# Gate rows as four column tiles on TensorE, squares of x on ScalarE, and the first low weight parts on VectorE

### Which function is being tuned?

```python
def decoder_layer(x, ...):
    h = rms_norm(x, norm_mix)
    proj = h @ w_in            # 1024 -> fq fk fv ff gq gk gv ga gb gz
    fq, fk, fv, ff, gq, gk, gv, ga, gb, gz = jnp.split(proj, SPLIT_POINTS, axis=-1)
    lf = jax.nn.log_sigmoid(ff + b_forget)             # 8 columns
    qkv_c, new_gdn_ctx = causal_depthwise_conv(jnp.concatenate([gq, gk, gv], -1), gdn_ctx, w_gdn_conv)
    beta = jax.nn.sigmoid(gb)                          # 4 columns
    g = -jnp.exp(gdn_a_log) * jax.nn.softplus(ga + gdn_dt_bias)   # 4 columns
    ...
    x = x + mix @ w_out
    h2 = rms_norm(x, norm_ffn)
    gate, up = jnp.split(h2 @ w_up, 2, axis=-1)
    ...
```

### Which lines change?

The gate rows are no longer split. Their 16 weight columns (padded to 32, and multiplied by the norm weight by VectorE) meet the raw float32 x; the eight tiles of 128 inputs go in turn to four groups of 32 output rows in one bank. ScalarE copies the four partial results out, and one product with a constant 0/1 matrix adds them and spreads them over the 96 rows. The two first units are now computed together, group by group, with the gate products between them. ScalarE squares all of x, where GpSimd did half. VectorE makes the low parts of wide units 1 to 8, those of the second to the eighth whole, each after the taps of the unit two before; GpSimd makes the rest. The first loads come in another order and in smaller pieces, there are 38 warm-up products for 26, the key sums of head 0 follow the first group of the fourth wide unit, and the squares ahead of the dense part are added by GpSimd, so that one product sums them where eight did.

```diff
 R_HI, R_LO = 64, 96
 R_F, R_A, R_B, GROWS = 0, 32, 64, 96
+WG_COLS, WG_TILES = 32, 4
+LOW_DVE = 8
...
-PROJ = [(t, g) for g in range(NG) for t in ("gate", 0)]
-PROJ += [(u, g) for u in range(1, len(TILES)) for g in (range(NG) if u in WIDE_UNITS else range(1))]
+PROJ = [(t, g) for g in range(NG) for t in (0, 1, "gate")]
+PROJ += [(u, g) for u in range(2, len(TILES)) for g in (range(NG) if u in WIDE_UNITS else range(1))]
...
+X_PIECES = (((0, 2), (2, 4), (4, 6), (6, KC)), ((0, 4), (4, KC)), ((0, KC),))
+WARM_UP = 38
...
-KEY_SUMS_AFTER = {("gq", 1): (0,), ("gz", 0): (2,), ("gz", 2): (3,)}
+KEY_SUMS_AFTER = {("gz", 0): (2,), ("gz", 2): (3,)}
...
+    for first in range(0, P, WG_COLS):
+        for col, n, row in ((0, FH, R_F), (0, FH, R_F + FH), (FH, GH, R_A), (FH + GH, GH, R_A + GH), (FH + GH, GH, R_B)):
+            for i in range(n):
+                c[first + col + i, CONST["gate_rows"].start + row + i] = 1.0
...
-        wg_hi, wg_lo = wg_parts[:, 0], wg_parts[:, 1]
+        wg = wg_parts[:, 0, :, 0:WG_COLS].bitcast(F32)
...
+        gate_part = kv_gdn[:, 5, 0:WIDE]
...
         def wait_low(eng, wi):
-            eng.wait_ge(S["w_lo_ready"] if wi else S["w_lo_first"], wi or 2)
+            if wi < LOW_DVE:
+                eng.wait_ge(S["w_lo_first"], wi + 2)
+            else:
+                eng.wait_ge(S["w_lo_ready"], wi - LOW_DVE + 1)
...
             sp.dma_start(wg_raw, t["wg"]).then_inc(S["wg_in"], 16)
-            load_x(0)
-            for u in range(UNITS):
+            load_x(0, 0)
+            sp.dma_start(slot(0)[:, 0:KC // 2], t["units"][0][:, 0:KC // 2]).then_inc(S["unit_half_in"], 16)
+            load_x(0, 1)
+            sp.dma_start(slot(0)[:, KC // 2:], t["units"][0][:, KC // 2:]).then_inc(unit_in[0], 16)
+            load_x(0, 2)
+            load_x(0, 3)
+            sp.dma_start(slot(1), t["units"][1]).then_inc(unit_in[1], 16)
+            load_x(1, 0)
+            sp.dma_start(consts[:], t["consts"]).then_inc(S["consts_in"], 16)
+            load_x(1, 1)
+            load_x(2, 0)
+            for u in range(2, UNITS):
...
+                if u == 2:
+                    sp.dma_start(h_own, t["x_own"]).then_inc(S["own_in"], 16)
...
@@ -548,13 +563,6 @@
                 pool.wait_ge(S["w_hi_ready"], wi + 2)
                 pool.tensor_tensor(w_lo[:, wi % 2], slot(WIDE_UNITS[wi]), w_hi[:, wi % 2].bitcast(F32), ALU.subtract).then_inc(S["w_lo_ready"], 1)
-            for g in range(NG):
-                if g == NG - 1:
-                    low_parts(1)
-                pool.wait_ge(x_in_sem[g][-1], 16)
-                if g:
-                    pool.wait_ge(S["x_summed"], g)
-                pool.tensor_tensor(x_sq[:, SQ_ACT:], x_in[g][:, SQ_ACT:], x_in[g][:, SQ_ACT:], ALU.mult).then_inc(S["x_sq_pool"], 1)
...
             for wi in range(2, len(WIDE_UNITS)):
-                low_parts(wi)
+                if wi >= LOW_DVE:
+                    low_parts(wi)
...
+            for pair in range(KC // 2):
+                pool.wait_ge(S["mid_squared"], 2 * pair + 2)
+                pool.tensor_tensor(x_sq2[:, 2 * pair], x_sq2[:, 2 * pair], x_sq2[:, 2 * pair + 1], ALU.add)
+                pool.drain()
+                if pair:
+                    ins = pool.tensor_tensor(x_sq2[:, 0], x_sq2[:, 0], x_sq2[:, 2 * pair], ALU.add)
+                    pool.drain()
+            ins.then_inc(S["mid_added"], 1)
...
-                if key == "gate" or key in WIDE_UNITS:
-                    if key == "gate":
-                        pe.wait_ge(S["wg_lo_ready"], 1)
...
+                if key in WIDE_UNITS:
+                    wi = WIDE_UNITS.index(key)
+                    if wi:
+                        wait_low(pe, wi)
+                    hi, lo = w_hi[:, wi % 2], w_lo[:, wi % 2]
                     for k in range(KC):
-                        if key == "gate":
+                        if key == 0:
                             pe.wait_ge(S["x_lo_ready"], KC * g + k + 1)
-                        elif key == 0 and k % (KC // 2) == 0:
+                        if key == 0 and g == 0 and k % (KC // 2) == 0:
                             pe.wait_ge(S["w_lo_first"], 1 + k // (KC // 2))
-                        mm = split_products(pe, out[0:rows, 0:GRP], hi[:, k], lo[:, k], x_hi[:, k, group(g)], x_lo[:, k, group(g)], k == 0, k == KC - 1)
+                        mm = split_products(pe, out[:, 0:GRP], hi[:, k], lo[:, k], x_hi[:, k, group(g)], x_lo[:, k, group(g)], k == 0, k == KC - 1)
...
+            def gate_products(g):
+                r = PROJ_AT["gate", g]
+                if proj_before(r):
+                    pe.wait_ge(S["proj_out"], proj_before(r))
+                pe.wait_ge(S["wg_ready"], 1)
+                for k in range(KC):
+                    q = k % WG_TILES
+                    mm = pe.matmul(ps[q * WG_COLS:(q + 1) * WG_COLS, proj_bank(r), 0:GRP], wg[:, k], x_in[g][:, k], start=k < WG_TILES, stop=k >= KC - WG_TILES)
+                mm.then_inc(S["gate_raw"], 1)
+            def gate_rows_summed(g):
+                if g == 0:
+                    pe.wait_ge(S["consts_in"], 16)
+                pe.wait_ge(S["gate_copied"], g + 1)
+                pe.matmul(ps[0:GROWS, proj_bank(PROJ_AT["gate", g]), 0:GRP], const("gate_rows"), gate_part[:, group(g)], start=True, stop=True).then_inc(S["proj_done"], 1)
...
             def key_sums(h):
...
             for g in range(NG):
-                project("gate", g)
                 project(0, g)
-                if g:
-                    sums(g - 1)
-            for u in range(1, len(TILES)):
+                gate_products(g)
+                project(1, g)
+                gate_rows_summed(g)
+                sums(g)
+            for u in range(2, len(TILES)):
                 kind, h = TILES[u]
                 for g in range(NG if u in WIDE_UNITS else 1):
                     project(u, g)
-                    if (u, g) == (1, 1):
-                        sums(NG - 1)
                     if (kind, g) == ("fk", 0):
                         coupled(h)
+                    if (kind, h, g) == ("gv", 1, 0):
+                        key_sums(0)
...
-                    if f == 0 and y == 0:
-                        for n in range(KC):
-                            pe.wait_ge(S["mid_squared"], n + 1)
-                            mm = pe.matmul(ps[:, 4, 0:MIXC], ones, x_sq2[:, n], start=n == 0, stop=n == KC - 1)
-                        mm.then_inc(S["mid_summed"], 1)
+                    if f == 0 and y == 1:
+                        pe.wait_ge(S["mid_added"], 1)
+                        pe.matmul(ps[:, 4, 0:MIXC], ones, x_sq2[:, 0], start=True, stop=True).then_inc(S["mid_summed"], 1)
...
-                if wi == 0:
-                    copy(w_hi[:, 0, 0:KC // 2], slot(0)[:, 0:KC // 2]).then_inc(S["w_hi_ready"], 1)
-                    copy(w_hi[:, 0, KC // 2:], slot(0)[:, KC // 2:]).then_inc(S["w_hi_ready"], 1)
+                copy(w_hi[:, wi % 2], slot(u)).then_inc(S["w_hi_ready"], 1)
+            def split_first(hf):
+                tiles = slice(hf * KC // 2, (hf + 1) * KC // 2)
+                if hf:
+                    wait_unit(act, 0)
                 else:
-                    copy(w_hi[:, wi % 2], slot(u)).then_inc(S["w_hi_ready"], 1)
+                    act.wait_ge(S["unit_half_in"], 16)
+                copy(w_hi[:, 0, tiles], slot(0)[:, tiles]).then_inc(S["w_hi_ready"], 1)
+            def gate_copy(g):
+                act.wait_ge(S["gate_raw"], g + 1)
+                copy(gate_part[:, group(g)], ps[:, proj_bank(PROJ_AT["gate", g]), 0:GRP]).then_inc(S["gate_copied"], 1)
...
-            act.wait_ge(S["wg_in"], 16)
-            copy(wg_hi, wg_raw).then_inc(S["wg_hi_ready"], 1)
             act.wait_ge(S["params_in"], 16)
-            def high_parts(g):
-                for k in range(KC):
+            def high_parts(g, tiles=range(KC)):
+                for k in tiles:
                     for piece, (a, b) in enumerate(X_PIECES[g]):
                         if k == a:
                             act.wait_ge(x_in_sem[g][piece], 16)
...
             def squares(g):
                 if g:
                     act.wait_ge(S["x_summed"], g)
-                act.activation(x_sq[:, 0:SQ_ACT], x_in[g][:, 0:SQ_ACT], ACT.Square).then_inc(S["x_sq_act"], 1)
-            high_parts(0)
-            split(0)
+                act.activation(x_sq, x_in[g], ACT.Square).then_inc(S["x_sq_act"], 1)
+            high_parts(0, range(0, 2))
+            split_first(0)
+            high_parts(0, range(2, 4))
+            split_first(1)
+            high_parts(0, range(4, KC))
+            split(1)
             squares(0)
+            gate_copy(0)
             high_parts(1)
-            high_parts(2)
             squares(1)
             token_rstd(0)
-            split(1)
+            gate_copy(1)
+            high_parts(2)
             squares(2)
+            split(2)
+            gate_copy(2)
             token_rstd(1)
             token_rstd(2)
```

(91 more changed lines are left out.)

### What does the profiler show before the change?

The page is one execution under the profiler, slowest core; times in us unless marked ns, Lnnn a source line. Parts: engine busy times, 40 slices in busy tenths (PEclk is TensorE's granted clock), DMA queues, the critical chain, the costliest instruction groups (busy, mean ns, idle before and its releaser), DMA issues.

```text
span 496.8 us, 9681 instructions; the slowest of 8 cores (493.6 to 496.8 us)
## 1 busy us (share of the span) xinstructions
PE 477.3 (96%) x3919; PEld 456.7 (92%) x3919; DVE 260.0 (52%) x627; ACT 192.9 (39%) x346; POOL 119.7 (24%) x162
## 2 busy tenths in 40 slices
PE   6899999999999999999999999899999999999995
PEld 6899998999989999999996688888999999999995
DVE  2974998657787222312313668466447666662002
ACT  3695794746786342101204645433131101011101
POOL 1131302234234311157876170000000000000000
PEclk8899999999999999999998999899999999999999
DMA  7961232033330343220017500449688989886601
GB/s 221 304 193 44 86 84 70 17 85 86 86 84 1 84 108 96 46 94 1 1 46 108 171 3 21 154 143 335 187 299 305 290 293 294 289 291 246 257 3 43
DMA packets 28908, 69.18 MB, mean 139 GB/s; under 512 B 11208, under 2 KB 13520, under 8 KB 28480
## 3 DMA queue, kind: packets, MB, share of 16 engines
q1 hardware_dynamic: 28112, 64.05, 42.0%
q0 software_dynamic: 320, 4.23, 2.6%
q10 hardware_dynamic: 432, 0.28, 0.2%
HBM read 65.84 MB, written 2.72 MB: 138 GB/s over the span
## 4 chain that ended last, share of the span: by engine, by line
PE 84%; ACT 6%; DVE 4%; issue 2%; DMA 2%; DVEq 1%; ACTq 1%; SPq 0%
PE ps L1139 16%; PE ps L189 11%; PE ps L190 11%; PE ps L191 11%; PE ps L1160 8%; PE ps L670 3%; PE ps L1072 2%; DMA k_fox<-in_x 2%; PE ps L1091 2%; PE ps L1106 2%; PE ps L732 1%; PE ps L890 1%; PE ps L871 1%; PE ps L1084 1%; DVE kv_gdn L1516 1%
## 5 line engine op out<-in xcount | busy, mean ns | idle before, releaser
L189 PE MATMUL ps<-x_hi,w_hi 128*128 128x342 f32 x384 | 125.7, 327 | 1.4 <-DVE ext L1478 1.1
L190 PE MATMUL ps<-x_lo,w_hi 128*128 128x342 f32 x384 | 122.7, 319 | 0.0
L191 PE MATMUL ps<-x_hi,w_lo 128*128 128x342 f32 x384 | 122.4, 319 | 0.0
L1139 PE MATMUL ps<-h_ffn,dense_ring 128*128 128x131 f32 (+1 forms) x704 | 79.4, 275 | 0.0
L1139 PEld LDWEIGHTS ps<-h_ffn,dense_ring 128*128 128x128 f32 x704 | 79.2, 191 | 0.0
L189 PEld LDWEIGHTS ps<-x_hi,w_hi 128*128 128x128 f32 x384 | 72.4, 188 | 2.3 <-DVE ext L1478 1.3
L190 PEld LDWEIGHTS ps<-x_lo,w_hi 128*128 128x128 f32 x384 | 72.3, 188 | 0.6
L191 PEld LDWEIGHTS ps<-x_hi,w_lo 128*128 128x128 f32 x384 | 72.3, 188 | 0.0
L549 POOL TENSOR_TENSOR w_lo<-ring,w_hi 128x1024 fp32r<-128x1024 f32 x15 | 37.4, 2496 | 129.2 <-ACT w_hi L1171 129.2
L1516 DVE SCALAR_TENSOR_TENSOR kv_gdn<-ext,gconv,kv_gdn 128x1028 f32<-128x1028 f32 x24 | 42.2, 1759 | 7.7 <-ACT kv_gdn L1171 6.5
L1160 PE MATMUL ps<-f_act,dense_ring 128*128 128x129 f32 x352 | 40.0, 274 | 0.0
(11 more groups left out here) (316 smaller groups left out, 779.6 us busy)
## 6 DMA issues: line engine op xcount, KB each, us to landing
dense_ring<-in_units SPq DMA_DIRECT2D x70, 512.0 KB, 5.5
ring<-in_units SPq DMA_DIRECT2D x32, 512.0 KB, 5.6
v_fox<-in_x SPq DMA_DIRECT2D x2, 684.0 KB, 13.2
owned<-in_x SPq DMA_DIRECT2D x1, 1368.0 KB, 19.9
k_fox<-in_x SPq DMA_DIRECT2D x2, 342.0 KB, 6.1
k_fox<-in_x SPq DMA_DIRECT2D x1, 684.0 KB, 9.6
consts<-in_consts SPq DMA_DIRECT2D x1, 540.5 KB, 15.4
v_fox<-in_x_own SPq DMA_DIRECT2D x1, 536.0 KB, 17.3
```

The costliest lines, as they stand in the source:

```text
L189: pe.matmul(out, w_hi, a_hi, start=first, stop=False)
L190: pe.matmul(out, w_hi, a_lo, start=False, stop=False)
L191: return pe.matmul(out, w_lo, a_hi, start=False, stop=last)
L1139: mm = pe.matmul(ps[:, 2 * (f % 2) + y, 0:cols.stop - cols.start], slot(u)[:, k], h_ffn[:, k, cols], start=k == 0, stop=k == KC - 1)
```

### What were the times without the change?

| | |
|---|---|
| median of 3 runs | 500.09 us (499.56 to 500.69) |
| the profiled execution | 498.63 us |
| its span, slowest core | 496.8 us (cores 493.6 to 496.8) |
| mean granted TensorE clock of that core | 0.986 |
| TensorE busy | 477.3 us, 96% |
| VectorE busy | 260.0 us, 52% |
| ScalarE busy | 192.9 us, 39% |
| GpSimd busy | 119.7 us, 24% |
| share of TensorE in the chain that ended last | 84% |

### What was predicted before the run?

TensorE was taken as nearly full, VectorE just behind. Most of the 5 to 6 us gate saving was not kept; 1 to 2 us at the fifth unit, less a lower-clock stretch, plus 1.7 us gave 497.3 us, range 492.0 to 502.0.

### Faster or slower?

The edit hardly moved the run time (+0.46%).

The changed kernel took 501.82 us, the median of 7 runs (500.81 to 502.79), against 499.56 us for the kernel before (498.39 to 500.69, 7 runs): ratio 1.0046, 95% interval 1.0029 to 1.0064. It is slower by some 2.3 us.

What follows compares the result with a forecast made beforehand.

Steps and rivals of the forecast that it cites:

- the low part of the fourth wide unit: On VectorE behind the second unit's taps: predicted ready near 63 us, 4 us ahead of the kernel before.
- the gate rows and the front: Three groups of gate products cost 6 us, TensorE saves 5 to 6 us; most of this gain not kept.
- The third wide unit: With the first waits shortened, TensorE could enter this unit up to 8 us earlier.
- the sum of squares ahead of the dense part: Before the dense part, 16 records (2.0 us busy) fall to 2: about 1.7 us saved and kept.
- GpSimd out of VectorE's way: Without GpSimd beside VectorE, two operations like that of 61.14 us should shrink by 2 us each.
- the start of the fifth unit: Held by key norm, first tap and low part to near 81 us against about 82.5; 1 to 2 us kept.
- VectorE's gate work: Ahead of the fourth unit's low part on VectorE: predicted to start some 5 us sooner.
- short stretch at a lower clock: After TensorE's wait: a short loss, given no size, taken off the 1 to 2 us kept at the fifth unit.
- The rival that was named: Waits for low parts behind taps repeat at units four to eight, 1 to 2 us each: 503 us; slower 0.22.

### Why was the prediction wrong?

The prediction said 497.3 us, faster with a chance of 0.66. The time came out at 501.82 us against 499.56 us, slower by 0.46%: inside the range of 492 to 502 us, but on the other side of the kernel before.

**The main cause.** VectorE makes the low part of the fourth wide unit only after the taps of the second, and the key sums of head 0 stand behind the first group of the fourth unit. (The low parts of the second and the third unit stand further ahead in VectorE's queue, not behind taps.) So TensorE waits 7.9 us for the low part, ScalarE 10.3 us for the sums, VectorE 12.3 us for ScalarE, and TensorE again 3.3 us for a bank that VectorE has not emptied. From the second own unit to the fifth wide unit it took 32.9 us, before 20.1 us. That loses 12.8 us, more than the 5.8 us won up to there. With only that one low part, 1.23 us of VectorE, made before the gate logs, the kernel took 490.1 us, ratio 0.981; with only the key sums put back ahead of the unit, 493.0 us, ratio 0.989; with both, 489.8 us, ratio 0.983; with the low parts from the third unit on made by GpSimd again, 493.6 us, ratio 0.990. Most of the harm needs both placements: with an early low part the late sums cost nothing that shows (the stretch takes 22.6 to 23.0 us with them late, 22.6 to 22.8 us with them early). With early sums the late low part still costs 3.8 us of it (26.6 against 22.8 us). Even with both moved the stretch takes 2.7 us more than the 20.1 us before; that rest was not taken apart.

**From there to the end.** These are the slowest cores of the two kernels. The lead of 5.8 us at the second own unit is a lag of 7.0 us at the fifth wide unit and 8.4 us at the sixth (107.97 against 99.59 us), since the clock fell a second time. Short gaps that the kernel before had from 140 to 160 us are gone, and at the wide unit behind the last own unit the lag is 7.0 us again (229.17 against 222.19 us). It is 4.1 us where the dense part begins: the kernel before had a mean clock of 0.97 from 240 to 340 us on its slowest core, the changed kernel 1.00; how much of the 2.9 us that explains was not worked out. The dense part wins 1.6 us, the span ends 3.4 us later. The front won 5.6 to 9.8 us, core for core, and the profiled slowest core is one of the two with the least.

**Nearly right: the gate rows and the front.** Three groups of gate rows were put at 6 us; they measured 7.0 us (products 2.0, 1.4 and 1.4 us, summing 2.2 us) in place of 72 products. The third wide unit was expected up to 8 us earlier; on the slowest core TensorE reached the own unit ahead of it 5.4 us earlier (44.73 against 50.09 us), on the eight cores, core for core, 5.2 to 9.4 us earlier. The Trainium skill, "TensorE: Matmul & The Clock Gate", section "Measured speedup vs the span model", gives 2.38 times for three column tiles side by side; no run here has the same products untiled, so this case does not test it.

**Right: the sum of squares ahead of the dense part.** It was put at 1.7 us. From the first product of the dense up part to the end of that part took 80.8 us before (368.95 to 449.79 us) and 79.3 us after (373.03 to 452.30 us): 1.6 us, kept.

**Right in kind: GpSimd out of VectorE's way.** Two operations were to shrink by 2 us each; they went from 2.75 and 2.74 us to 0.81 and 0.75 us. With GpSimd making the low parts again in the changed kernel, one was back at 2.69 us and a unit's taps at 5.98 us instead of 4.02 us.

**The step that failed: the start of the fifth unit.** The prediction saw the low part behind the taps and the key norm behind the sums, and put the fifth unit near 81 us against about 82.5, so that 1 to 2 us were kept. It started at 90.81 against 83.79 us on the slowest cores. On six other cores it started at 86.2 to 87.6 us, still later than before. Three terms were too small:

- the low part was put near 63 us and was done at 67.6 us, 4.6 us later. VectorE's gate work, expected to start 5 us earlier, started at 49.2 us against 50.0 us, held by ScalarE's token norm of the third group (a wait of 2.3 us). This is the term in which the cores differ: on the six others the gate work started 2.5 to 4.8 us earlier than before, and the fourth unit began at 64.2 to 65.4 us. TensorE's wait was 7.9 us on all eight, because the low part comes 9.9 us after the second own unit on each, however early the front; a larger lead did not shorten it;
- the "short stretch at a lower clock" was 6.4 us for one group that takes 3.8 us: 2.6 us, and it lies inside the series, so all behind it moves. With small products put into the wait the clock stayed at 1.00, the series was 1.9 us shorter, and the kernel took 500.3 us. Three cores of that run had no lower clock at all from 50 to 240 us, and lost 9.5 us there;
- the release of the bank was left out: the low part of the fifth unit was ready at 88.3 us, the unit started at 90.8 us: 2.5 us. The kernel before already waits 1.1 us for that bank, which the 82.5 us left out as well.

Together 9.7 us, which is what the fifth unit is late against 81 us. The middle of the series was right: from the key sums to the low part of the fifth unit the prediction leaves some 14 us (63 and 3.8 us to 81 us), and 14.1 us were measured (74.18 to 88.3 us).

**The rival that was named.** Waits for low parts at each of the units four to eight were to give 503 us. The time came near, but not that way: behind the first 30 us the trace has one wait for a low part, at the fourth unit, and one for a bank, at the fifth, and from 100 to 240 us TensorE is busy without a gap.

**Clock.** On the slowest core the granted clock fell to 0.50 in the 7.9 us wait, was 0.50 from 68 to 72 us under full work, and 1.00 again from 74 us. The Trainium skill, "TensorE: Matmul & The Clock Gate", section "What's actually happening", says that "the default state is throttled, and activity releases the throttle"; by that rule the products after a long wait run slowly at first, and the trace agrees.

### What carries over to other kernels?

When work moves from a side engine to one that is nearly full, ask for each piece what stands ahead of it in the new queue, and place it by the time its user needs it, not behind the work it is listed with: 1.23 us in the right place were worth over 11 us here (ratio 1.0046 to 0.9809). Two late pieces in one series of engines (product, norm, tap, bank) can cost more together than each alone (32.9 against 22.8 us here, 10.1 us, where the late low part alone costs 3.8 us and the late sums alone about nothing), and undoing either can cure most of it; so follow the series through every engine to the next unit, with the lower clock after the wait in the sum.

### What did the runs show of the hardware?

VectorE beside GpSimd: a 96x1026 multiply and add with per-row constants took 2.74 us in the kernel before, ending 0.56 us after GpSimd's low part (60.01 + 3.31 = 63.32 us against 63.88 us), and 0.75 us without it; GpSimd's own operation took 3.31 us that time where another took 2.36 us. That looks like waiting for one another, not like sharing. The Trainium skill, "SBUF — State Buffer", section "SBUF: two separate sides", states just that: VectorE, in a two-port mode or with two SBUF inputs, and GpSimd share a port pair that whichever starts first locks for its whole instruction. The trace agrees: 2.74 us less the time until GpSimd ended (2.18 us) leaves 0.56 us of work, and the operation before it, 2.75 us from 49.99 us beside a GpSimd operation that ended at 52.19 us, leaves 0.55 us.

A short wait can also be followed by the lower clock: with the low part moved early, the longest wait from 40 to 100 us on the slowest core was 1.1 us, near 69 us, and yet its clock was 0.50 from 74 to 78 us:

```profile
66.00:70.00 4.00, 3.29 (x22) 3.01 (x20) 3.91 (x5) 3.90 (x6) 0.00 (x0) 1.00 0.00 0
70.00:74.00 4.00, 3.64 (x22) 3.53 (x23) 2.17 (x10) 3.91 (x4) 0.00 (x0) 0.72 0.02 4
74.00:78.00 4.00, 4.00 (x16) 4.00 (x15) 3.85 (x4) 0.95 (x1) 0.00 (x0) 0.50 0.00 0
```

A wait of the same length does not always do so. On core 5 of the same run a wait of 1.1 us ended at 66.96 us, and the clock stayed at 1.00 up to 78 us. In the changed kernel a wait of 3.3 us ahead of the fifth unit stands on all eight cores: the clock fell behind it on cores 4 to 7 (0.50 or 0.51 in the lowest 2 us) and stayed at 1.00 on cores 0 to 3. Between the second own unit and the wide unit behind the last own unit the first four needed 171.1 to 171.9 us, the others 168.8 to 168.9 us. What decides it was not tried.
